# S5 chains in PSUM, S5 tables in the stick-breaking heads, mLSTM inverses on ScalarE

## What was changed

The S5 chain on VectorE works in place in two PSUM banks (6 and 7); the projection's tiles take turns in three banks after the first four; the outputs `y_ps` of all four groups share bank 5. The twelve VectorE operations for the tables go into the heads of stick-breaking attention, one in each of 12 heads; ScalarE makes part 0 of the tables in the projection behind the heads and parts 1 to 3 beside the input projection of the second block, and a chain waits only for its own part. In mLSTM ScalarE makes 1/den as exp(-ln den) and 1/rms as exp(-0.5 ln(mean + eps)); the denominator's sum moves from bank 6 to the head's own bank; the squares of head h-1 come behind the outputs of head h; the two halves of a head are normed side by side; the filler matmuls ahead of a head's squares are 8 and not 32.

```diff
-S5_BESIDE = 2200
+S5_BESIDE = 400
-S5_TABLE_AT = (14, 17, 20, 23)
+S5_SINES_AT = {1: 1, 3: 2, 5: 3}
...
@@ add_projection, ScalarE @@
             refill(k, act, packet + n)
+            for step in beside[n:n + 1]:
+                step(act)
...
@@ stick_breaking, ScalarE @@
-            if n in S5_TABLE_AT:
-                s5_table(k, act, S5_TABLE_AT.index(n))
         act.preload_act_table_set(EXP_AND_LN)
@@ stick_breaking, VectorE @@
         steps = list(s5_steps(k, dve))
+        tables = steps[-3 * S5_PARTS:]
+        steps = steps[:-3 * S5_PARTS]
...
+            if 2 <= h < 2 + len(tables):
+                tables[h - 2][1]()
+                k.dve.settle(dve)
             if h >= 2 and (h - 2) % 2 == 1:
...
-    add_projection(k, block, AT["sb_out"], k.mix_ready, k.mixes)
+    add_projection(k, block, AT["sb_out"], k.mix_ready, k.mixes,
+                   [lambda act: None, lambda act: s5_table(k, act, 0)])
...
@@ input_and_states @@
-    v, hh, t4 = take(2, TOK), take(2, 2, TOK), take(4, TOK)
+    hh, t2 = take(2, 2, TOK), take(2, TOK)
...
-    bank = (0, 1, 2, 7)
-    y_ps = [ps[:, 5 + j // 2, (j % 2) * SEQ:(j % 2 + 1) * SEQ] for j in range(4)]
+    bank = [0, 1, 2, 5] + [n % 3 for n in range(32)]
+    y_ps = [ps[:, 5, (j % 2) * SEQ:(j % 2 + 1) * SEQ] for j in range(4)]
+    turned, rms_inv = ps[:, 6:8, 0:TOK], ps[:, 6:8, TOK:TOK + P]
...
-        act.wait_ge(k.s5_made, S5_PARTS)
         between_act(k, act, r, final, gain)
         for n in range(36):
             refill(k, act, p0 + n)
+            if n in S5_SINES_AT:
+                s5_table(k, act, S5_SINES_AT[n])
...
-        dve.wait_ge(k.s5_made, S5_PARTS)
         for c in range(S5_C):
+            wr, wi = turned[:, 0, :], turned[:, 1, :]
+            dve.wait_ge(k.s5_made, c // (S5_C // S5_PARTS) + 1)
             dve.wait_ge(k.s5_bu, c + 1)
...
-            k.dve(dve.tensor_tensor(t4[:, 0, :], br, ec[:, c, :], ALU.mult))
-            k.dve(dve.tensor_tensor(t4[:, 1, :], bi, es[:, c, :], ALU.mult))
-            k.dve(dve.tensor_tensor(t4[:, 2, :], bi, ec[:, c, :], ALU.mult))
-            dve.tensor_tensor(t4[:, 3, :], br, es[:, c, :], ALU.mult).then_inc(k.s5_bu_used, 1)
+            k.dve(dve.tensor_tensor(wr, br, ec[:, c, :], ALU.mult))
+            k.dve(dve.tensor_tensor(t2[:, 0, :], bi, es[:, c, :], ALU.mult))
+            k.dve(dve.tensor_tensor(wi, bi, ec[:, c, :], ALU.mult))
+            dve.tensor_tensor(t2[:, 1, :], br, es[:, c, :], ALU.mult).then_inc(k.s5_bu_used, 1)
             k.dve.settle(dve)
+            k.dve(dve.tensor_tensor(wr, wr, t2[:, 0, :], ALU.add))
             dve.wait_ge(k.s5_bu_used, c + 1)
-            k.dve(dve.tensor_tensor(v[:, 0, :], t4[:, 0, :], t4[:, 1, :], ALU.add))
-            k.dve(dve.tensor_tensor(v[:, 1, :], t4[:, 2, :], t4[:, 3, :], ALU.subtract))
+            k.dve(dve.tensor_tensor(wi, wi, t2[:, 1, :], ALU.subtract))
             empty(4 + 2 * c)
             k.dve.settle(dve)
...
-            for i in range(2):
-                k.dve(dve.tensor_tensor_scan(v[:, i, :], rr, v[:, i, :], 0.0, ALU.mult, ALU.add))
+            for w in (wr, wi):
+                k.dve(dve.tensor_tensor_scan(w, rr, w, 0.0, ALU.mult, ALU.add))
             k.dve.settle(dve)
-            k.dve(dve.tensor_tensor(t4[:, 0, :], v[:, 0, :], ec[:, c, :], ALU.mult))
-            k.dve(dve.tensor_tensor(t4[:, 1, :], v[:, 1, :], es[:, c, :], ALU.mult))
-            k.dve(dve.tensor_tensor(t4[:, 2, :], v[:, 0, :], es[:, c, :], ALU.mult))
-            k.dve(dve.tensor_tensor(t4[:, 3, :], v[:, 1, :], ec[:, c, :], ALU.mult))
+            k.dve(dve.tensor_tensor(t2[:, 0, :], wi, es[:, c, :], ALU.mult))
+            k.dve(dve.tensor_tensor(t2[:, 1, :], wr, es[:, c, :], ALU.mult))
+            k.dve.settle(dve)
+            k.dve(dve.tensor_tensor(wr, wr, ec[:, c, :], ALU.mult))
+            k.dve(dve.tensor_tensor(wi, wi, ec[:, c, :], ALU.mult))
             empty(5 + 2 * c)
...
@@ input_and_states, TensorE @@
-            if n == 3:
-                pe.wait_ge(k.var_made, 1)
-                pe.wait_ge(k.rms_ready, r + 1)
-            tiles.wait_free(pe, n)
+            if n >= 4:
+                tiles.wait_emptied(pe, n - 4 if n < 7 else n - 3)
...
@@ mlstm, ScalarE (decays(0), decays(1) ahead) @@
+        def inverse(h):
+            d = den[:, h % 2, :]
+            act.wait_ge(k.ml_den, h + 1)
+            k.act(act.activation(d, d, ACT.Ln))
+            k.act.settle(act)
+            act.activation(d, d, ACT.Exp, scale=-1.0).then_inc(k.ml_inv, 1)
+        def root(h):
+            q = rms[:, h % 2, :]
+            act.wait_ge(k.ml_ss, h + 1)
+            k.act(act.activation(q, ps[:, 7, 0:SEQ], ACT.Ln, bias=k.eps, scale=1.0 / ML_D))
+            k.act.settle(act)
+            act.activation(q, q, ACT.Exp, scale=-0.5).then_inc(k.ml_rms, 1)
         for h in range(ML_H):
+            inverse(h)
+            if h >= 1:
+                root(h - 1)
             act.wait_ge(k.ml_hz, h + 1)
...
-            act.wait_ge(k.ml_ss, h + 1)
-            act.activation(rms[:, h % 2, :], ps[:, 7, 0:SEQ], ACT.Sqrt, bias=k.eps, scale=1.0 / ML_D
-                           ).then_inc(k.ml_rms, 1)
+        root(ML_H - 1)
@@ mlstm, VectorE: no reciprocals @@
-            divided(h)
+            denominator(h)
             if h:
                 normed(h - 1)
+            divided(h)
         normed(ML_H - 1)
@@ mlstm, TensorE @@
-            keep_warm(k, pe, 32, 7, SEQ)
+            keep_warm(k, pe, 8, 7, SEQ)
...
             outputs(h)
+            if h >= 1:
+                squares(h - 1)
             if h + 2 < ML_H:
                 stab(h + 2)
-            squares(h)
+        squares(ML_H - 1)
         pe.wait_ge(k.ml_rms, ML_H)
         keep_warm(k, pe, 40, 7)
```

More of the change, by code:

```diff
@@ L683, in feed_forward, with add_projection @@
     k.x_made = [(k.x_added, 4 * q + c // 2 + 1) for c in range(DC)]
-def add_projection(k, block, packet, ready, count):
+def add_projection(k, block, packet, ready, count, beside=()):
     tiles = Tiles(k, ["D"] * 8)
@@ L1106, in _ @@
                                   None, ALU.mult).then_inc(k.dve_emptied, 1)
-            beside(3 * S5_BESIDE)
+            beside(5 * S5_BESIDE)
         beside(10 ** 9)
@@ L1318, in empty @@
             dve.wait_ge(k.tile_done, p0 + n + 1)
-            b = ps[:, bank[n % 4], :]
+            b = ps[:, bank[n], :]
             if n < 12:
@@ L1360, in _ @@
                 dve.wait_ge(k.s5_cu, c - 1)
-            k.dve(dve.tensor_tensor(hh[:, b, 0, :], t4[:, 0, :], t4[:, 1, :], ALU.subtract))
+            k.dve(dve.tensor_tensor(hh[:, b, 0, :], wr, t2[:, 0, :], ALU.subtract))
             k.dve.settle(dve)
-            dve.scalar_tensor_tensor(out=hh[:, b, 1, :], in0=t4[:, 2, :], scalar=-1.0, in1=t4[:, 3, :],
+            dve.scalar_tensor_tensor(out=hh[:, b, 1, :], in0=t2[:, 1, :], scalar=-1.0, in1=wi,
                                      op0=ALU.mult, op1=ALU.subtract).then_inc(k.s5_h, 1)
             if c == 0:
-                k.dve(dve.reciprocal(k.rms_first, k.rms_first))
+                k.dve(dve.reciprocal(rms_inv, k.rms_first.rearrange("p (a b) -> p a b", a=2)))
             if 1 <= c <= DC:
                 g = sm["gains"][:, final * DC + c - 1:final * DC + c]
-                xc = k.x[:, c - 1, META:TOK]
-                dve.scalar_tensor_tensor(out=xc, in0=xc, scalar=g, in1=k.rms_first, op0=ALU.mult, op1=ALU.mult)
+                xc = k.x[:, c - 1, META:TOK].rearrange("p (a b) -> p a b", a=2)
+                dve.scalar_tensor_tensor(out=xc, in0=xc, scalar=g, in1=rms_inv, op0=ALU.mult, op1=ALU.mult)
             if c % 4 == 3:
@@ L1405, in tile @@
         def tile(n):
-            if n == 3:
-                pe.wait_ge(k.var_made, 1)
-                pe.wait_ge(k.rms_ready, r + 1)
-            tiles.wait_free(pe, n)
+            if n >= 4:
+                tiles.wait_emptied(pe, n - 4 if n < 7 else n - 3)
             wait_packet(k, pe, p0 + n)
             t0, T = (0, TOK) if n < 12 else (META, SEQ)
-            mm_packet(k, pe, p0 + n, ps[:, bank[n % 4], 0:T], t0, T, chunks=None if n else DC * e0
+            mm_packet(k, pe, p0 + n, ps[:, bank[n], 0:T], t0, T, chunks=None if n else DC * e0
                       ).then_inc(k.tile_done, 1)
@@ L1427, in cu @@
             pe.wait_ge(k.s5_h, c + 1)
+            if c % 4 == 0 and j:
+                pe.wait_ge(k.s5_y, j)
             for i, w in enumerate((cre, cim)):
@@ L1636, in weighted, with denominator @@
                                      in1=dm[:, b, 2, P:SEQ], op0=ALU.mult, op1=ALU.mult).then_inc(k.ml_sT, 1)
+        def denominator(h):
+            b = h % 2
+            dve.wait_ge(k.ml_num, h + 1)
+            k.dve(dve.scalar_tensor_tensor(out=den[:, b, :], in0=ps[:, b, 0:SEQ], scalar=-1.0, in1=em[:, b, :],
+                                           op0=ALU.mult, op1=ALU.max))
+            k.dve.settle(dve)
+            dve.tensor_tensor(den[:, b, :], ps[:, b, 0:SEQ], den[:, b, :], ALU.max).then_inc(k.ml_den, 1)
```

(31 more changed lines are left out.)

## What the kernel has to compute

```python
def s5_branch(u, ...):            # 32 groups, 64 complex states each
    a_bar = jnp.exp(lam * dt)
    bu = jnp.einsum('blgc,gpc->blgp', u32.astype(jnp.complex64), b_bar)
    _, states = lax.associative_scan(combine, (a_seq, bu), axis=1)   # h = a_bar * h + bu, over time
    y = jnp.real(jnp.einsum('blgp,gcp->blgc', states, c)) + d * u32
    y = jax.nn.gelu(y)
    return y * jax.nn.sigmoid(y @ w_glu + b_glu)

def mlstm_chunk_step(carry, xs):  # 4 heads of 256
    s = jnp.einsum('bhtd,bhsd->bhts', q, k) * w_intra
    den = jnp.sum(s, axis=-1) + w_inter * jnp.einsum('bhd,bhtd->bht', n_vec, q)
    h = num / jnp.maximum(jnp.abs(den), jnp.exp(-m_t))[..., None]
# after it, in mlstm_branch:
    h = jax.nn.sigmoid(z) * h
    h = h * lax.rsqrt(jnp.mean(h * h, axis=-1, keepdims=True) + NORM_EPS)
    h = h * norm_g + skip * xc
```

## The kernel as it stood

| | before |
|---|---|
| time, median of 3 | 2206.14 us |
| profiled execution: time, span | 2205.23 us, 2203.5 us |
| granted TensorE clock, mean over the span | 0.986 |
| TensorE busy | 1985.0 us (90%) |
| VectorE busy | 1307.1 us (59%) |
| ScalarE busy | 925.1 us (42%) |
| GpSimd busy | 1266.1 us (57%) |
| chain that ended last, by engine | TensorE 62%, VectorE 16%, DMA 14%, ScalarE 5%, issue 3% |
| the S5 chains in the span | from about 1139 to 1305 us |
| the heads of mLSTM | from about 1383 to 1450 us |

### Profiler output for the unedited kernel

How to read it: one execution, slowest core, us unless ns; L and a number is a source line. 1 busy time by engine, 2 the same in 40 slices (tenths; PEclk the granted TensorE clock), 3 DMA queues, 4 the chain that set the end, 5 groups by cost and what they waited for, 6 DMA issues and landing times.

```text
span 2203.5 us, 33510 instructions
## 1 busy us (share of the span) xinstructions
PE 1985.0 (90%) x12046; PEld 1531.0 (69%) x12046; DVE 1307.1 (59%) x2392; ACT 925.1 (42%) x1717; POOL 1266.1 (57%) x700
## 2 busy tenths in 40 slices
PE   8999999999999988999998787999998787777777
PEld 7999889999999876899986655568553232222222
DVE  4445454544545654444459994554876776766764
ACT  4434534444444447444442223214554344444443
POOL 7887747886888571588854451035754344333342
PEclk9999999999999999999999999999999999999999
DMA  7555435555555441355543321034999999999997
GB/s 237 181 184 169 145 105 155 185 185 162 173 182 185 138 134 48 106 182 182 185 124 101 105 77 48 1 105 136 393 420 421 421 421 421 421 421 421 421 420 304
DMA packets 98129, 486.18 MB, mean 221 GB/s; under 512 B 11872, under 2 KB 12896, under 8 KB 65008
## 3 DMA queue, kind: packets, MB, share of 16 engines
q1 hardware_dynamic: 60304, 213.30, 30.8%
q0 software_dynamic: 36864, 268.45, 29.4%
q10 hardware_dynamic: 864, 3.15, 0.4%
HBM read 483.81 MB, written 1.05 MB: 220 GB/s over the span
## 4 chain that ended last, share of the span: by engine, by line
PE 62%; DVE 16%; DMA 14%; ACT 5%; issue 3%; POOL 1%; DVEq 0%; ACTq 0%; POOLq 0%
PE ps L164 15%; PE ps L166 15%; PE ps L165 15%; DMA arena<-uv_tab,arena 14%; PE ps L1998 8%; PE ps L208 2%; DVE arena L2156 2%; DVE arena L1354 1%; ACT arena L1913 1%; PE ps L247 1%; DVE arena L1351 1%; DVE arena L1345 1%; DVE arena L1481 1%; DVE arena L467 1%; DVE h L621 1%
## 5 line engine op out<-in xcount | busy, mean ns | idle before, releaser
L434 POOL TENSOR_TENSOR split<-raw,split 128x1024 fp32r<-128x1024 f32 x392 | 952.2, 2431 | 552.3 <-ACT split L194 543.7
L194 ACT ACTIVATE split<-raw 128x1024 fp32r<-128x1024 f32 x398 | 421.2, 1058 | 683.7 <-PE ps L166 682.1
L164 PE MATMUL ps<-xs,split 128*128 128x256 f32 (+1 forms) x2384 | 684.6, 287 | 20.8 <-DVE arena L1095 9.6
L165 PE MATMUL ps<-xs,split 128*128 128x256 f32 (+1 forms) x2384 | 675.1, 283 | 0.0
L166 PE MATMUL ps<-xs,split 128*128 128x256 f32 (+1 forms) x2384 | 674.6, 283 | 0.0
L1998 PE MATMUL ps<-arena 128*128 128x512 f32 x1024 | 499.1, 619 | 118.4 <-ACT arena L1913 118.3
L164 PEld LDWEIGHTS ps<-xs,split 128*128 128x128 f32 x2384 | 454.4, 191 | 42.2 <-issue 15.1
L1998 PEld LDWEIGHTS ps<-arena 128*128 128x128 f32 x1024 | 179.8, 191 | 428.4 <-ACT arena L1913 280.8
L2048 POOL DMA_INDIRECT arena<-uv_tab,arena x256 | 273.2, 1067 | 351.0 <-PE ps L1998 323.8
L166 PEld LDWEIGHTS ps<-xs,split 128*128 128x128 f32 x2384 | 455.3, 191 | 0.0
L165 PEld LDWEIGHTS ps<-xs,split 128*128 128x128 f32 x2384 | 452.6, 190 | 2.0 <-issue 1.7
(11 more groups left out here) (358 smaller groups left out, 2005.3 us busy)
## 6 DMA issues: line engine op xcount, KB each, us to landing
raw<-wstream SPq DMA_DIRECT2D x402, 512.0 KB, 3.6
arena<-uv_tab,arena POOLq DMA_INDIRECT x256
arena<-small SPq DMA_DIRECT2D x1, 1291.0 KB
arena<-xT SPq DMA_DIRECT2D x1, 1024.0 KB, 5.5
arena<-keys ACTq DMA_DIRECT2D x1, 1024.0 KB, 6.6
arena<-rows ACTq DMA_DIRECT2D x1, 512.0 KB, 4.3
raw<-rows ACTq DMA_DIRECT2D x1, 512.0 KB, 7.8
out<-raw ACTq DMA_DIRECT2D x1, 512.0 KB, 7.8
```

Source lines behind the costliest of these rows:

```text
L164: pe.matmul(out, w_hi, x_hi, start=start, stop=False, **kw)
L165: pe.matmul(out, w_hi, x_lo, start=False, stop=False, **kw)
L194: act.activation(parts_of(k, m)[0], raw_slot(k, m), ACT.Copy).then_inc(k.hi_done, 1)
L434: pool.tensor_tensor(lo, raw_slot(k, n), hi.bitcast(F32), ALU.subtract).then_inc(k.lo_done, 1)
```

## A guess before measuring

VectorE was taken to pace the S5 stage before the change and TensorE after it. Gains of 30 (S5) + 5 (mLSTM) - 4 (heads) + 3 (ScalarE) = 34 us gave 2206 - 34 = 2172 us, 8 in 10 between 2156 and 2186.

## Measured

Faster: a run takes 2.4% less time than it did.

The change takes 2153.81 us (median of four runs, 2152.78 to 2159.78) where the kernel before takes 2206.62 us beside it: ratio 0.9764, 95% interval 0.9743 to 0.9785. The profiled execution spans 2151.0 us against 2203.5 us, 52.5 us less.

A forecast was written before the change was run, and what follows sets the result against it.

The forecast's parts named there:

- An operation with both inputs in SBUF is held while GpSimd subtracts, one that reads PSUM is not.: S5 chain: VectorE's SBUF-only operations are held up (2.63 and 1.45 us), PSUM ones not (0.43); VectorE falls from 10.15 to 7.1 us.
- TensorE then sets the pace at about 8.1 us a chain, so a chain gains 2 us and not 3.: S5 stage: TensorE's own work is 10.15 less 1.99 us a chain; sixteen chains give 32 us, counted as 30.
- three waits of 1 us each: S5 loop: three waits for an output product, with only three tile banks, may cost 1 us each.
- The input projection of stick-breaking gives nothing back.: Input projection of stick-breaking: the prediction has no term for any gain there.
- The heads pay 4 us for the table operations: Stick-breaking heads: table operations of an estimated 1.5 us, two a pair, exceed VectorE's gaps; 4 us charged for 12 heads.
- ScalarE gives 3 back: Before the first stick-breaking head: ScalarE's last table no longer stands there, giving back 3 us.
- mLSTM gains 5 us.: mLSTM's end: only an earlier last root counts; reciprocals and table loads leave the chain, squares no longer delay outputs; 5 us.

## Afterwards

### Why the prediction was right in part and wrong in its sum

The kernel gained 52.8 us (ratio 0.9764) where 34 were forecast. There are two main causes. VectorE's part of the S5 chains is no longer held by GpSimd: 31 us. VectorE's and ScalarE's work for the S5 tables no longer holds up the input projection of stick-breaking attention: 18 us there, and 3 us at the first head behind it. The 18 us were left out of the forecast.

- *An operation with both inputs in SBUF is held while GpSimd subtracts, one that reads PSUM is not.* Right. With the two running arrays of the chain put back in SBUF, and nothing else, the kernel took 2191.15 us, 33 us more than the change when each is set against the kernel before beside it; the held operations ended 0.3 us after a subtraction's end. With GpSimd's subtraction cut to an eighth in the kernel before, the chain, still in SBUF, ran nearly without the holds (the operation held longest fell from 1.95 to 0.68 us on the mean), and the kernel took 28 us less. The Trainium skill, "SBUF — State Buffer", section "Who interferes with whom", states that a VectorE instruction with two SBUF inputs contends with a GpSimd instruction that reads SBUF, and that one with at most one such input does not, outside the modes in which it uses two ports. This case's traces agree for the chain's operations (2.63 us against 0.43). One SBUF input does not always suffice: a table operation that reads one array in SBUF took 2.45 us beside GpSimd and 0.72 us without; no trace here shows which mode it ran in.

- *TensorE then sets the pace at about 8.1 us a chain, so a chain gains 2 us and not 3.* Right: 8.11 us measured, though VectorE needs only 6.6 us, and TensorE's waits for the chain's last operation went from 27.7 us to none. The stretch went from 165.3 to 134.2 us, 31.1 us less; 30 were forecast (32 less three waits of 1 us each would be 29).

- *The input projection of stick-breaking gives nothing back.* This was not said but assumed, without a reason: the sum priced the tables' move only by what it costs the heads, plus the last ScalarE part that stood before the first head. At the end of that projection VectorE does wait for TensorE (20.4 us in two waits). Earlier in it VectorE was the pace: busy 29.5 us of 30, with 6.4 and 5.8 us of table operations between two emptied tiles. TensorE waited 13.2 us for tiles, and at a lower clock, 0.95 on the mean where the changed kernel has 1.00, the same products kept it busy 5.1 us longer. The projection went from 94.75 to 76.43 us. With the tables put back as before the kernel took 2176.32 us, by the same reckoning 19 us more than the change, with nearly the same waits as before. With only the short S5 operations bunched as before (2200 elements of work behind a tile, not 400) it took 2163.11 us, 4 us more than the change, with intervals that overlap, and the projection took 83.5 us. So about 7 of the 18 us come from spreading these, which the forecast does not mention, and about 11 from the tables' move. This is the step that failed: 34 + 18 = 52 us. That it explains the whole difference is partly luck, since the other errors nearly cancel: 1.1 us more from the chains, 4.3 less from mLSTM, 2.6 less paid by the heads, 0.2 more given back by ScalarE.

- *The heads pay 4 us for the table operations, ScalarE gives 3 back.* The give-back was 3.2 us. The cost was 1.4 us: an operation of 1088 elements took 1.28 or 0.72 us and not 1.5, and the twelve, 13.2 us together, fitted for the most part into VectorE's gaps.

- *mLSTM gains 5 us.* Wrong in size: 0.7 us. The last root came 2.2 us earlier against the start of the heads (56.2 us behind it, 58.4 before). The 40 fillers behind it began 1.38 us after its start instead of 0.53, of which a second operation, since the root is now two, makes 0.46; that leaves 1.3. The fillers took 10.99 us instead of 10.41, since TensorE had stood idle for squares and root with fewer fillers between: the granted clock was 0.50 over the last 8.9 us before them, the lower of its two levels (1.2 GHz), where before it was 0.99. With 32 fillers instead of 8 ahead of the last two heads' squares, the clock was 1.00 there, these squares fell from 2.08 to 1.03 us and 2.07 to 1.13 us, and the 40 fillers took 8.81 us; but the last root stood 56.3 us behind the start of the heads, since their first half ran 1.6 us longer in that execution. So the clock takes part of what is missing from the 5 us, and the order of root, norm and division may take the rest; the shares are open.

### What to carry to other kernels

When work is moved out of a stage, look at that stage along its whole length, not only at its end: list which engine waits for which in every stretch, and price the leaving as carefully as the arriving. Here the leaving was worth 18 us and the arriving cost 1.4. VectorE operations with two inputs in SBUF that GpSimd holds up can be freed by putting one of the two in PSUM, but the gain ends at the next engine's own work: a chain fell to TensorE's 8.11 us, not to VectorE's 6.6. A filler that is taken out has to be priced with the clock that it kept up: with 8 fillers instead of 32 the last 40 took 10.99 us and not 8.81.

### What was not expected of the hardware

In-place operations in PSUM cost VectorE the same as in SBUF: 0.44 us against 0.43 to 0.44 us for 272 elements, and a pair of scans 1.33 us in either place. Waits of 4 to 5 us on TensorE came with more lost time than their own: in the kernel with only the short operations bunched, one wait of 4.3 us was followed by a granted clock of 0.50 from 765 to 770 us, the lower of the two levels (1.2 GHz), and the stretch was longer by 7.1 us.
